# A router in plain fp32 with the turned rows as stationary data, the first expert's rows gathered in turned form, and the gates computed later

## The chip, the cores and the metric

The kernel runs on one core of one Trainium2 chip. The metric is the device time of one execution in microseconds (us); lower is better. TensorE multiplies matrices: a stationary tile is loaded (PEld in the profile), a moving one streams past it, and the result lands in PSUM. VectorE (DVE), ScalarE (ACT) and GpSimd (POOL) do elementwise work, SyncE (SP) issues most loads. Each engine takes its instructions in the order of the program; they wait for each other by semaphores.

## What is computed

Two decoder layers over 256 rows of 1024 numbers in fp32, each a token mixer (three kinds of attention) and a channel mixer. The channel mixer of the first layer is a dense SwiGLU, that of the second is a choice of 2 out of 8 experts for each row:

```python
def _moe(u, router_w, w_gate, w_up, w_down):
    logits = jnp.einsum('bsd,de->bse', u, router_w)
    top_val, top_idx = lax.top_k(logits, TOP_K)
    gates = jax.nn.softmax(top_val, axis=-1)
    combine = jnp.sum(jax.nn.one_hot(top_idx, N_EXPERTS) * gates[..., None], axis=-2)
    y = combine[..., 0:1] * _swiglu(u, w_gate[0], w_up[0], w_down[0])
    for e in range(1, N_EXPERTS):
        y = y + combine[..., e:e+1] * _swiglu(u, w_gate[e], w_up[e], w_down[e])
```

Here u is the normed row block (1024 wide), router_w is 1024 x 8, and each expert has a hidden width of 2816.

## The kernel before

The 256 rows are two blocks of 128. Every product in reduced form (fp32r) is done as three: each operand is split into a high part (a copy, on ScalarE) and a low part (a subtraction, on VectorE), and `three` (lines 1398 to 1400) multiplies high by high, high by low and low by high. Weights come in units of 128 x 2048 numbers (1 MB) through SP's queue into nine slots of `raw`; ScalarE makes `w_high` (line 562), VectorE `w_low` (line 895), each unit into one of three buffers. An expert has 11 steps of three units: two for gate and up, one for down. Program order on every engine is written out by hand; semaphores carry the dependences.

The stage that the change touches lies between the second token mixer and the first expert. Before the change it runs like this:

- `residual` (line 930) adds the mixer's result to a row block on VectorE; `sum_squares` (576) on ScalarE and `scale_of` (468, 471) on POOL give its scale; `norm` (906, VectorE) writes `rows`.
- `turn_block` (1381) turns a block with eight transposes into two PSUM banks; `split_block` copies them to `act_high` (583) and `act_low` (913).
- The router: 24 fp32r products of an 8-column weight with 256 moving columns into an 8 x 256 result; VectorE copies it (1247), TensorE turns it (1690), VectorE copies it again (1249).
- VectorE ranks the experts of each row (1252 to 1258, `chosen`), then computes the gates (1260 to 1268), with one Exp on ScalarE (811), after which ScalarE loads the table for SiLU (812). TensorE counts, for each row, how many earlier rows chose the same expert (1696 to 1700, `rank`).
- `make_take` (1284) builds a 0/1 matrix `take` that picks an expert's rows. `gather` (1717, 1718) multiplies it with `rows_high` and `rows_low`; `take_x` (823) copies the result to `x_rows`, `turn_x` (1727) turns it, `split_x` (828) and `low_x` (1291) split it into `act_high` and `act_low`.
- Then the first expert's gate-and-up products start, and ScalarE applies SiLU (751).

`keep_warm(n)` (1528) issues n products of a constant tile whose result nobody reads. For the other seven experts the gathering lies inside the loop over steps.

Of the kernel before, what the change touches and what calls it, by code (L numbers as in the profile page):

```python
# [19 lines left out]
F32 = mybir.dt.float32  # L20
# [15 lines left out]
def hybrid_trunk(nc, x, mix_norm, w_in, forget_bias, head_norm, w_out, ffn_norm,  # L36
# [35 lines left out]
    with ctx:  # L72
# [3 lines left out]
        def sem(name):  # L76
            return ctx.enter_context(nc.semaphore(name))
# [19 lines left out]
        small_high = sb("small_high", [P, KC, EXPERTS], F32R)  # L97
        small_low = sb("small_low", [P, KC, EXPERTS], F32R)
# [44 lines left out]
        logits_t = sb("logits_t", [EXPERTS, S], F32, ffn)  # L143
# [33 lines left out]
        router_high_done = sem("router_high_done")  # L177
        router_low_done = sem("router_low_done")
# [51 lines left out]
        logits_done = sem("logits_done")  # L230
# [11 lines left out]
        logits_turned = sem("logits_turned")  # L242
        logits_copied = sem("logits_copied")
# [312 lines left out]
        def _(act):  # L556
# [135 lines left out]

            def mix(layer):
# [36 lines left out]
                if layer == 0:  # L730
                    split_block(times + 2, 2, 0)
                sum_squares(2 * layer + 2, 1)
# [68 lines left out]
            act.wait_ge(router_loaded, 16)  # L801
            act.activation(small_high[:, :, :], small_raw[:, :, :], ACT.Copy).then_inc(router_high_done, 1)
# [4 lines left out]
            for t in range(TB):  # L807
                act.activation(rows_high[:, t, :], rows[:, t, :], ACT.Copy).then_inc(rows_high_done, 1)
            mix_high(1, MIX_UNITS + 2)
            act.wait_ge(shifted, 1)  # L810
            act.activation(gate[:, :, :], gate[:, :, :], ACT.Exp).then_inc(gate_exp, 1)
            act.preload_act_table_set("silu_and_others")

            def experts(number):
# [77 lines left out]
        def _(dve):  # L892
# [196 lines left out]

            def mix(layer):  # L1090
# [69 lines left out]
                if layer == 0:  # L1160
                    split_block(times + 2, 2, 0)
                    mix_low(layer, MIX_UNITS + 1)
                norm(2 * layer + 2, 3 * layer + 3, 1)
# [57 lines left out]
            def nothing():  # L1221
# [4 lines left out]
            dve.wait_ge(router_high_done, 1)  # L1226
            dve.tensor_tensor(small_low[:, :, :], small_raw[:, :, :], small_high[:, :, :].bitcast(F32),
                              ALU.subtract).then_inc(router_low_done, 1)
            ffn_steps(DENSE_BASE, 0, TB, DENSE_BASE % SPLITS, nothing, nothing, lambda i: mix_low(1, i))
            mix(1)  # L1230
            for t in range(TB):
                dve.wait_ge(rows_high_done, t + 1)
                dve.tensor_tensor(rows_low[:, t, :], rows[:, t, :], rows_high[:, t, :].bitcast(F32),
                                  ALU.subtract).then_inc(rows_low_done, 1)

# [3 lines left out]
            def chain(ins):  # L1239
# [7 lines left out]
            dve.tensor_copy(logits_t[:, :], bank(0)[0:E, 0:S]).then_inc(logits_copied, 1)  # L1247
            dve.wait_ge(logits_turned, 1)
# [11 lines left out]
            chain(dve.tensor_reduce(top[:, :], logits[:, :, :], AX_X, ALU.max))  # L1260
            dve.tensor_tensor(gate[:, :, :], logits[:, :, :], top[:, :].unsqueeze(2).to_broadcast([P, TB, E]),
                              ALU.subtract).then_inc(shifted, 1)
            dve.wait_ge(gate_exp, 1)
            dve.wait_ge(chosen_done, 1)
            chain(dve.tensor_tensor(gate[:, :, :], gate[:, :, :], chosen[:, :, :], ALU.mult))
            chain(dve.tensor_reduce(gate_sum[:, :], gate[:, :, :], AX_X, ALU.add))
            chain(dve.reciprocal(gate_sum[:, :], gate_sum[:, :]))
            chain(dve.tensor_tensor(gate[:, :, :], gate[:, :, :],
                                    gate_sum[:, :].unsqueeze(2).to_broadcast([P, TB, E]), ALU.mult))
# [3 lines left out]
            chain(dve.tensor_reduce(most[:, :], bank(5)[:, TB * E:(TB + 1) * E], AX_X, ALU.max))  # L1273
            dve.tensor_scalar(spill[:, :], most[:, :], float(slots), None, ALU.is_gt).then_inc(spill_done, 1)

            def experts(number):
# [11 lines left out]
                def low_x(n):  # L1288
                    for b, g in enumerate((1, 3)):
# [85 lines left out]
        def _(pe):  # L1375
# [149 lines left out]
            def keep_warm(count):  # L1525

                for _ in range(count):
                    pe.matmul(bank(7)[:, 0:P], ones[:, :], ones[:, :], start=True, stop=True)  # L1528
# [148 lines left out]
            for t in range(TB):  # L1677
                turn_block(6, 2, t)
            keep_warm(5)
            pe.wait_ge(act_low_done, 24)  # L1680
            pe.wait_ge(router_low_done, 1)
            E = EXPERTS
            for k in range(KC):
                ins = three(bank(0)[0:E, 0:S], small_high[:, k, :], small_low[:, k, :], act_high[:, k, :],
                            act_low[:, k, :], k == 0, k == KC - 1)
            ins.then_inc(logits_done, 1)
            keep_warm(4)
            pe.wait_ge(logits_copied, 1)
            for t in range(TB):
                ins = pe.transpose(bank(6)[:, E * t:E * (t + 1)], logits_t[:, t * P:(t + 1) * P], ident[0:E, 0:E])  # L1690
            ins.then_inc(logits_turned, 1)
            keep_warm(9)
# [11 lines left out]
            def experts(number):  # L1704
# [4 lines left out]

                def gather(n):  # L1710
# [9 lines left out]
                    for t in range(TB):  # L1720
                        ins = pe.transpose(bank(6)[:, t * P:(t + 1) * P], take[:, t, :].bitcast(F32), ident[:, :])
                    ins.then_inc(take_turned, 1)

                def turn_x(n):
                    pe.wait_ge(x_rows_done, n * 2 + 2)
# [3 lines left out]
                    ins.then_inc(x_turned, 1)  # L1729
# [61 lines left out]
```

## Time and profile before

| | |
|---|---|
| median of 3 runs | 1319.64 us (1319.1 to 1320.58) |
| the profiled execution | 1320.88 us, its span 1319.1 us |
| busy share of the span | TensorE 96%, weight load 81%, VectorE 75%, ScalarE 62%, POOL 4% |
| mean granted TensorE clock | 0.986 |
| products of lines 1398 to 1400 in the chain that ended last | 77% of the span |

The span goes from the first to the last instruction; the execution's own time has some launch and end around it. The granted clock is 1.00 at 2.4 GHz and 0.50 at 1.2 GHz. In a row of the time order, the first number is the start, the second the time from the start of the first instruction to the end of the last of a group, xN the count of records, and the square brackets give idle time of that engine just before and what ended it. A plain fp32 product has two records, an fp32r product one.

### The profile page before, as it was taken

The numbers are of one execution on the slowest core, as the hardware profiler recorded it, in microseconds if no ns is written. First come the engines' busy times: TensorE is split into PE (matmuls) and PEld (weight loads), VectorE is DVE, ScalarE is ACT, GpSimd is POOL, SyncE is SP. The second block draws the span as 40 slices with busy tenths as digits, with TensorE's granted clock in tenths as the row PEclk, the third lists the DMA queues.
The fourth block names the chain that finished last, engine by engine and source line by source line (L and its number), as shares of the span: only waits on it lengthen the run. The fifth ranks groups of instructions, "written<-read, shape, count | busy, mean of one in ns | idle before, by whom it ended". The sixth has DMA issues, their size and how long they took to land.

```text
span 1319.1 us, 18639 instructions
## 1 busy us (share of the span) xinstructions
PE 1266.5 (96%) x6328; PEld 1062.3 (81%) x6328; DVE 993.1 (75%) x952; ACT 818.4 (62%) x815; POOL 55.9 (4%) x98
## 2 busy tenths in 40 slices
PE   8998999999899889999999999999999999999996
PEld 7997778888689877888788788788788788788785
DVE  5757554444555666988988988988998988988986
ACT  4475444444346544777777777777777777777774
POOL 5100100000200100000000000000000000000000
PEclk9999999999899988999999999999999999999999
DMA  9842155557453243999999999999999999998991
GB/s 323 260 125 92 64 192 191 184 182 247 135 189 100 96 144 96 368 350 329 363 357 325 364 360 321 361 366 317 364 366 315 360 366 311 361 366 282 350 366 47
DMA packets 265867, 351.37 MB, mean 266 GB/s; under 512 B 11748, under 2 KB 230884, under 8 KB 265828
## 3 DMA queue, kind: packets, MB, share of 16 engines
q1 hardware_dynamic: 264820, 347.19, 78.4%
q0 software_dynamic: 1008, 3.67, 0.9%
q8 instruction: 24, 0.39, 0.1%
q14 instruction: 15, 0.12, 0.0%
HBM read 349.77 MB, written 1.05 MB: 266 GB/s over the span
## 4 chain that ended last, share of the span: by engine, by line
PE 86%; DVE 8%; issue 2%; ACT 2%; DMA 0%; POOL 0%; DVEq 0%; POOLq 0%; ACTq 0%
PE psum L1398 26%; PE psum L1400 26%; PE psum L1399 25%; DVE w_low L895 3%; PE psum L1637 2%; DVE resid L1301 1%; PE psum L1528 1%; PE psum L1425 1%; PE psum L1381 1%; PE psum L1717 1%; PE psum L1718 1%; PE psum L1727 1%; DVE rows L906 0%; DMA gain<-in_mix_norm 0%; PE psum L1463 0%
## 5 line engine op out<-in xcount | busy, mean ns | idle before, releaser
L895 DVE TENSOR_TENSOR w_low<-raw,w_high 128x2048 fp32r<-128x2048 f32 x329 | 752.6, 2292 | 174.1 <-ACT w_high L562 173.7
L562 ACT ACTIVATE w_high<-raw 128x2048 fp32r<-128x2048 f32 x329 | 628.9, 1914 | 129.2 <-PE psum L1400 128.8
L1398 PE MATMUL psum<-w_high,act_high 128*128 128x512 f32 x1008 | 406.1, 403 | 4.8 <-DVE act_low L913 3.3
L1400 PE MATMUL psum<-w_high,act_low 128*128 128x512 f32 x1008 | 396.1, 393 | 0.0
L1399 PE MATMUL psum<-w_low,act_high 128*128 128x512 f32 x1008 | 395.7, 393 | 0.0
L1398 PEld LDWEIGHTS psum<-w_high,act_high 128*128 128x128 f32 x1008 | 191.0, 190 | 44.0 <-DVE act_low L913 3.8
L1400 PEld LDWEIGHTS psum<-w_high,act_low 128*128 128x128 f32 x1008 | 190.8, 189 | 41.4
L1399 PEld LDWEIGHTS psum<-w_low,act_high 128*128 128x128 f32 x1008 | 191.4, 190 | 36.8
L1398 PE MATMUL psum<-w_high,hid_high 128*128 128x512 f32 x440 | 172.6, 392 | 2.5 <-DVE hid_low L1182 2.5
L1400 PE MATMUL psum<-w_high,hid_low 128*128 128x512 f32 x440 | 171.7, 390 | 0.0
L1399 PE MATMUL psum<-w_low,hid_high 128*128 128x512 f32 x440 | 171.3, 389 | 0.0
L755 ACT ACTIVATE hid_high<-psum 128x256 fp32r<-128x256 f32 (+1 forms) x99 | 40.4, 408 | 111.3 <-PE psum L1637 110.8
L751 ACT ACTIVATE gated<-psum 128x256 f32<-128x256 f32 (+1 forms) x99 | 40.5, 409 | 106.0 <-PE psum L1400 106.0
L1398 PEld LDWEIGHTS psum<-w_high,hid_high 128*128 128x128 f32 x440 | 82.6, 188 | 19.6 <-issue 2.9
L1400 PEld LDWEIGHTS psum<-w_high,hid_low 128*128 128x128 f32 x440 | 82.6, 188 | 17.2
L1399 PEld LDWEIGHTS psum<-w_low,hid_high 128*128 128x128 f32 x440 | 82.6, 188 | 16.6
L1398 PE MATMUL psum<-act_high,w_high 128*128 128x256 f32 x256 | 73.9, 289 | 0.0
L1400 PE MATMUL psum<-act_high,w_low 128*128 128x256 f32 x256 | 72.4, 283 | 0.0
L1399 PE MATMUL psum<-act_low,w_high 128*128 128x256 f32 x256 | 72.4, 283 | 0.0
L1182 DVE TENSOR_TENSOR hid_low<-psum,hid_high 128x256 fp32r<-128x256 f32 (+1 forms) x91 | 41.0, 451 | 28.2 <-ACT hid_high L755 28.2
L1177 DVE TENSOR_TENSOR hidden<-gated,psum 128x256 f32<-128x256 f32 (+1 forms) x91 | 40.6, 446 | 21.4 <-ACT gated L751 21.4
L1637 PE MATMUL psum<-ident,hidden 128*128 128x128 f32 x220 | 40.6, 274 | 10.7 <-DVE hidden L1177 9.7
(211 smaller groups left out, 932.0 us busy)
## 6 DMA issues: line engine op xcount, KB each, us to landing
raw<-in_moe_w_gate SPq DMA_DIRECT2D x176, 512.0 KB, 5.6
raw<-in_moe_w_up SPq DMA_DIRECT2D x176, 512.0 KB, 7.3
raw<-in_moe_w_down SPq DMA_DIRECT2D x88, 1024.0 KB, 7.4
raw<-in_w_in SPq DMA_DIRECT2D x24, 1024.0 KB, 9.0
raw<-in_dense_w_gate SPq DMA_DIRECT2D x22, 512.0 KB, 4.0
raw<-in_dense_w_up SPq DMA_DIRECT2D x22, 512.0 KB, 4.9
raw<-in_dense_w_down SPq DMA_DIRECT2D x11, 1024.0 KB, 4.9
raw<-in_w_out SPq DMA_DIRECT2D x8, 1024.0 KB, 5.6
```

The lines of the kernel that those rows point to most:

```text
L562: act.activation(w_high[:, split, :], raw[:, slot, :], ACT.Copy).then_inc(high_done, 1)
L751: act.activation(gated[:, 0:blocks, :], psum[:, 0:blocks, 0:256], ACT.Silu).then_inc(activated, 1)
L755: act.activation(hid_high[:, :, 0:blocks * P], bank(2)[:, 0:2 * blocks * P] .rearrange("p (c s) -> p c s", c=2), ACT.Copy).then_inc(hid_hi ...
L895: dve.tensor_tensor(w_low[:, split, :], raw[:, slot, :], w_high[:, split, :].bitcast(F32), ALU.subtract).then_inc(low_done, 1)
L1177: dve.tensor_tensor(hidden[:, 0:blocks, :], gated[:, 0:blocks, :], psum[:, 0:blocks, 256:512], ALU.mult).then_inc(hidden_done, 1)
L1182: dve.tensor_tensor(hid_low[:, :, 0:blocks * P], bank(2)[:, 0:2 * blocks * P].rearrange("p (c s) -> p c s", c=2), hid_high[:, :, 0:blocks ...
L1301: dve.scalar_tensor_tensor(r, bank(g), gate[:, t, bass.ds(e, 1)], r, ALU.mult, ALU.add)
L1381: ins = pe.transpose(bank(first_bank + 2 * t + j)[:, k * P:(k + 1) * P], rows[:, t, (4 * j + k) * P:(4 * j + k + 1) * P], ident[:, :])
L1398: pe.matmul(dst, lhs_high, rhs_high, start=first, stop=False)
L1399: pe.matmul(dst, lhs_high, rhs_low, start=False, stop=False)
L1400: return pe.matmul(dst, lhs_low, rhs_high, start=False, stop=last)
L1637: ins = pe.transpose(bank(2)[:, d0:d0 + P], hidden[:, t, c * P:(c + 1) * P], ident[:, :])
```

## The change

Three things are altered, all in the stage above.

1. The router is computed in plain fp32. ScalarE and VectorE each copy one of the two turned banks of a row block into `still_even` (a tile of the mixer that is free by then), and TensorE uses those as the stationary operand with `small_raw` (8 columns) moving: 16 products, whose result has rows on partitions already. The products of the first block come before the turning of the second. The high and low split of the router weight, the split of the turned rows, and the copy and turn of the logits are gone. The split of `rows` into `rows_high` and `rows_low` is spread over the stage.
2. For the first expert the gather has `rows_high` and `rows_low` as the stationary operand and `take` (128 columns) as the moving one, 32 products, so that the result is turned already. `x_turned` now counts halves, also in the loop.
3. The gate arithmetic, the count `most` and the flag `spill` go from before `make_take` to behind the third weight unit's `w_low`; ScalarE's Exp and table load go behind its split of x.

Names of semaphores aside, the core of the diff is, on ScalarE:

```diff
+            def turned_copy(t):
+                act.wait_ge(turned, 20 + 2 * t + 1)
+                act.activation(still_even[:, 0:4, t * P:(t + 1) * P], bank(2 + 2 * t)
+                               .rearrange("p (k s) -> p k s", k=4), ACT.Copy).then_inc(turned_by_act, 1)
+            def rows_split(t):
+                act.wait_ge(normed, NORMED[5] - TB + t + 1)
+                act.activation(rows_high[:, t, :], rows[:, t, :], ACT.Copy).then_inc(rows_high_done, 1)
...
+                rows_split(0)
                 sum_squares(2 * layer + 2, 1)
-                if layer:
-                    split_block(times + 2, 2, 0)
-                split_block(times + 2, 2, 1)
+                turned_copy(0)
+                turned_copy(1)
+                rows_split(1)
...
-                    act.wait_ge(gathered, n + 1)
+                    act.wait_ge(gathered, n - number)
...
                 def split_x(n):
-                    act.wait_ge(x_turned, n + 1)
                     for b, g in enumerate((1, 3)):
+                        act.wait_ge(x_turned, n * 2 + (b + 1))
...
-                take_x(n0)
                 split_x(n0)
+                if not number:
+                    act.wait_ge(shifted, 1)
+                    act.activation(gate[:, :, :], gate[:, :, :], ACT.Exp).then_inc(gate_exp, 1)
+                    act.preload_act_table_set("silu_and_others")
```

On VectorE:

```diff
+            def turned_copy(t):
+                dve.wait_ge(turned, 20 + 2 * t + 2)
+                dve.tensor_copy(still_even[:, 4:KC, t * P:(t + 1) * P], bank(3 + 2 * t)
+                                .rearrange("p (k s) -> p k s", k=4)).then_inc(turned_by_dve, 1)
...
+                rows_split(0)
+                turned_copy(0)
                 norm(2 * layer + 2, 3 * layer + 3, 1)
-                if layer:
-                    split_block(times + 2, 2, 0)
-                split_block(times + 2, 2, 1)
+                turned_copy(1)
...
                 make_take(0)
                 if not number:
                     mix_low(1, MIX_UNITS + 1)
+                low_x(n0)
+                if not number:
                     mix_low(1, MIX_UNITS + 2)
-                low_x(n0)
+                    gates()
```

On TensorE:

```diff
+            def route(t, part):
+                pe.wait_ge((turned_by_act, turned_by_dve)[part], t + 1)
+                for k in range(4 * part, 4 * part + 4):
+                    ins = pe.matmul(bank(6)[:, E * t:E * (t + 1)], still_even[:, k, t * P:(t + 1) * P], small_raw[:, k, :],
+                                    start=k == 0, stop=k == KC - 1)
+                return ins
+            turn_block(6, 2, 0)
+            keep_warm(9, 6)
+            pe.wait_ge(router_loaded, 16)
+            for part in range(2):
+                route(0, part)
+            turn_block(6, 2, 1)
+            route(1, 0)
+            route(1, 1).then_inc(logits_done, 1)
+            keep_warm(12)
...
+                def gather_turned(n):
+                    pe.wait_ge(take_done, n * 2 + 2)
+                    for k in range(KC):
+                        cs = slice(k * P, (k + 1) * P)
+                        dst = bank((1, 3)[k // 4])[:, (k % 4) * P:(k % 4 + 1) * P]
+                        for t in range(TB):
+                            pe.matmul(dst, rows_high[:, t, cs], take[:, t, :], start=t == 0, stop=False)
+                            ins = pe.matmul(dst, rows_low[:, t, cs], take[:, t, :], start=False, stop=t == TB - 1)
+                        if k % 4 == 3:
+                            ins.then_inc(x_turned, 1)
+                    turn_take()
...
-                gather(n0)
-                keep_warm(3)
-                turn_x(n0)
-                keep_warm(8)
+                gather_turned(n0)
+                pe.wait_ge(x_high_done, n0 * 2 + 1)
+                pe.wait_ge(x_low_done, n0 * 2 + 1)
+                gate_up_part(0, 0, unit0)
                 pe.wait_ge(x_high_done, n0 * 2 + 2)
                 pe.wait_ge(x_low_done, n0 * 2 + 2)
-                gate_up_part(0, 0, unit0)
                 gate_up_part(1, 1, unit0 + 1)
```

In the listings of program order below, a row is a line of code, an operation, its result and operands with the result's shape, and the semaphores that it waits for. ScalarE, from the split of the rows to the first SiLU (L562 is `w_high`, L828 the split of x, L751 the SiLU), before:

```order
L583 ACTIVATE act_high<-psum 128x4x128 [waits turned] x4
L808 ACTIVATE rows_high<-rows 128x1024 x2
L562 ACTIVATE w_high<-raw 128x2048 [waits used,unit_landed_3]
L811 ACTIVATE gate<-gate 128x16 [waits shifted]
L812 ACT_TABLE_LOAD
L823 ACTIVATE x_rows<-psum 128x512 [waits gathered]
```

The same place now (L557 is `w_high`, L830 the split of x, L760 the SiLU):

```order
L691 ACTIVATE still_even<-psum 128x4x128 [waits turned] x2
L696 ACTIVATE rows_high<-rows 128x1024 [waits normed]
L557 ACTIVATE w_high<-raw 128x2048 [waits used,unit_landed_3]
L830 ACTIVATE act_high<-psum 128x4x128 [waits x_turned] x2
L879 ACTIVATE gate<-gate 128x16 [waits shifted]
L880 ACT_TABLE_LOAD
L881 UNCONDITIONAL_BRANCH
L881 ISA
L556 ISA [waits unit_landed_4]
L557 ACTIVATE w_high<-raw 128x2048 [waits used]
```

The Exp and the table load have moved from ahead of the copies of the gathered rows to between the split of x and the next `w_high`. VectorE, from the rank copy to the first expert's product of SiLU and up, now (L1271 copies `rank`, L900 is `w_low`, L1304 the split of x):

```order
L1271 COPY rank<-psum 128x16 [waits ranked]
L1296 TENSOR_SCALAR take<-iota_row,rank,chosen 128x128 [waits route_chain]
L1296 TENSOR_SCALAR take<-iota_row,rank,chosen 128x128
L900 TENSOR_TENSOR w_low<-raw,w_high 128x2048 [waits high_done]
L1304 TENSOR_TENSOR act_low<-psum,act_high 128x4x128 [waits x_high_done] x2
L900 TENSOR_TENSOR w_low<-raw,w_high 128x2048 [waits high_done]
L1275 TENSOR_REDUCE top<-logits 128x2
L1276 TENSOR_TENSOR gate<-logits,top 128x16 [waits route_chain]
L1280 TENSOR_TENSOR gate<-gate,chosen 128x16 [waits chosen_done,gate_exp]
```

Before, lines 1260 to 1268 (the gates) stood ahead of the rank copy, and both `w_low` stood ahead of the split of x. TensorE at the router, now (L1396 is `turn_block`, L1543 `keep_warm`, L1698 the router):

```order
L1543 MATMUL psum<-ones 128x128 x9
L1698 MATMUL psum<-small_raw,still_even 128x8 [waits turned_by_act,router_loaded]
L1698 MATMUL psum<-small_raw,still_even 128x8 x3
L1698 MATMUL psum<-small_raw,still_even 128x8 [waits turned_by_dve]
L1698 MATMUL psum<-small_raw,still_even 128x8 x3
L1396 MATMUL psum<-ident,rows 128x128 [waits normed]
L1396 MATMUL psum<-ident,rows 128x128 x7
L1698 MATMUL psum<-small_raw,still_even 128x8 [waits turned_by_act]
L1698 MATMUL psum<-small_raw,still_even 128x8 x3
L1698 MATMUL psum<-small_raw,still_even 128x8 [waits turned_by_dve]
L1698 MATMUL psum<-small_raw,still_even 128x8 x3
L1543 MATMUL psum<-ones 128x128 x12
```

Before, both blocks were turned first, and the 24 products of the router came after them.

## Rows read from the trace of the kernel before

**Rows 1.** The page's chain that ended last, by engine.

```profile
PE 86%; DVE 8%; issue 2%; ACT 2%; DMA 0%; POOL 0%; DVEq 0%; POOLq 0%; ACTq 0%
```

**Rows 2.** Time order of TensorE in the stage: start, us, operation.

```profile
490.73 1.03 PE L1381 MATMUL psum<-ident,rows 128*128 128x128 f32 x8
495.68 1.97 PE L1381 MATMUL psum<-ident,rows 128*128 128x128 f32 x8 [3.91 <-DVE rows L906]
...
504.38 2.27 PE L1528 MATMUL psum<-ones 128*128 128x128 f32 x18
506.55 0.39 PE L1696 MATMUL psum<-chosen,before 128*128 128x8 f32 x2
...
507.69 1.58 PE L1528 MATMUL psum<-ones 128*128 128x128 f32 x12
509.06 0.50 PE L1717 MATMUL psum<-rows_high,take 128*128 128x512 f32 x1
...
515.50 0.47 PE L1398 MATMUL psum<-w_high,act_high 128*128 128x512 f32 x1 [0.27 <-issue]
```

**Rows 3.** Time order of VectorE in the stage.

```profile
490.93 1.28 DVE L930 TENSOR_TENSOR resid<-resid,psum 128x512 f32<-128x512 f32 x2 [0.73 <-PE psum L1400]
494.34 1.28 DVE L906 SCALAR_TENSOR_TENSOR rows<-resid,rstd,gain 128x1024 f32<-128x1024 f32 x1 [2.12 <-POOL rstd L471]
...
499.26 2.36 DVE L1233 TENSOR_TENSOR rows_low<-rows,rows_high 128x1024 fp32r<-128x1024 f32 x2 [0.25 <-ACT rows_high L808]
...
507.94 0.17 DVE L1272 COPY rank<-psum 128x16 f32<-128x16 f32 x1
...
508.92 4.48 DVE L895 TENSOR_TENSOR w_low<-raw,w_high 128x2048 fp32r<-128x2048 f32 x2
```

**Rows 4.** VectorE's groups by shape: count, busy us, mean ns, idle before.

```profile
L1116 DVE COPY v_rows<-psum 128x512 f32<-128x512 f32 x8 | 5.1, 680 | 0.0
```

**Rows 5.** Time order of ScalarE in the stage.

```profile
492.25 1.06 ACT L576 ACTIVATE rows<-resid 128x1024 f32<-128x1024 f32 x1 [2.07 <-DVE resid L930]
...
493.30 1.06 ACT L583 ACTIVATE act_high<-psum 128x512 fp32r<-128x512 f32 x2
496.83 0.60 ACT L583 ACTIVATE act_high<-psum 128x512 fp32r<-128x512 f32 x1 [2.46 <-PE psum L1381]
...
506.81 0.22 ACT L811 ACTIVATE gate<-gate 128x16 f32<-128x16 f32 x1 [4.84 <-DVE gate L1261]
507.04 1.28 ACT L812 ACT_TABLE_LOAD   x1
...
518.52 1.92 ACT L562 ACTIVATE w_high<-raw 128x2048 fp32r<-128x2048 f32 x1 [3.95 <-PE psum L1400]
521.32 0.38 ACT L751 ACTIVATE gated<-psum 128x256 f32<-128x256 f32 x1 [0.88 <-PE psum L1400]
...
533.86 1.92 ACT L562 ACTIVATE w_high<-raw 128x2048 fp32r<-128x2048 f32 x1 [0.56 <-PE psum L1400]
```

**Rows 6.** Time order of TensorE in the first mixer's attention: an fp32r product with 128 columns.

```profile
74.19 0.30 PE L1428 MATMUL psum<-forget_pair,pick 128*128 128x128 f32 x1
74.33 0.65 PE L1425 MATMUL psum<-flow_t,still_even 128*128 128x256 f32 x2
```

**Rows 7.** SP's queue in the stage; the page's DMA issues (KB, us to landing).

```profile
513.65 0.37 SPq L370 DMA_DIRECT2D raw<-in_moe_w_gate  x1
...
raw<-in_moe_w_up SPq DMA_DIRECT2D x176, 512.0 KB, 7.3
```

**Rows 8.** Time order of POOL: the same one-column operation at two places.

```profile
155.76 2.09 POOL L468 TENSOR_SCALAR ssq<-ssq 128x1 f32<-128x1 f32 x1 [4.70 <-ACT rows L576]
...
493.48 0.19 POOL L468 TENSOR_SCALAR ssq<-ssq 128x1 f32<-128x1 f32 x1 [4.60 <-ACT rows L576]
```

**Rows 9.** The clock: TensorE's last idle before it fell; the low stretch (granted clock third from last).

```profile
462.90 0.43 PE L1463 MATMUL psum<-v_rows,prob_t 128*128 128x64 f32 x2 [1.48 <-ACT prob_t L651]
...
463.90:470.60 6.70, 6.35 (x18) 5.29 (x19) 4.88 (x13) 1.36 (x4) 0.00 (x0) 0.50 0.52 160
```

More of the change, by code:

```diff
@@ L805, in _ @@
             mix(1)
-            for t in range(TB):
-                act.activation(rows_high[:, t, :], rows[:, t, :], ACT.Copy).then_inc(rows_high_done, 1)
             mix_high(1, MIX_UNITS + 2)
-            act.wait_ge(shifted, 1)
-            act.activation(gate[:, :, :], gate[:, :, :], ACT.Exp).then_inc(gate_exp, 1)
-            act.preload_act_table_set("silu_and_others")
             def experts(number):
@@ L1088, in attention, with rows_split @@
                 o_gain(1)
+            def turned_copy(t):
+                dve.wait_ge(turned, 20 + 2 * t + 2)
+                dve.tensor_copy(still_even[:, 4:KC, t * P:(t + 1) * P], bank(3 + 2 * t)
+                                .rearrange("p (k s) -> p k s", k=4)).then_inc(turned_by_dve, 1)
+            def rows_split(t):
+                dve.wait_ge(rows_high_done, t + 1)
+                dve.tensor_tensor(rows_low[:, t, :], rows[:, t, :], rows_high[:, t, :].bitcast(F32),
+                                  ALU.subtract).then_inc(rows_low_done, 1)
             def mix(layer):
@@ L1162, in mix @@
                     mix_low(layer, MIX_UNITS + 1)
+                    norm(2, 3, 1)
+                    split_block(times + 2, 2, 1)
+                    return
+                rows_split(0)
+                turned_copy(0)
                 norm(2 * layer + 2, 3 * layer + 3, 1)
-                if layer:
-                    split_block(times + 2, 2, 0)
-                split_block(times + 2, 2, 1)
+                turned_copy(1)
             def ffn_steps(base, first_step, blocks, split0, begun, x_part, following):
@@ L1258, in _, with gates @@
             dve.tensor_scalar(chosen[:, :, :], place[:, :, :], float(TOP_K), None, ALU.is_lt).then_inc(chosen_done, 1)
[L1260 to L1269, printed above, removed]
+            rows_split(1)
             dve.wait_ge(ranked, 1)
             chain(dve.tensor_copy(rank[:, :, :], bank(5)[:, 0:TB * E].rearrange("p (t e) -> p t e", t=TB)))
-            chain(dve.tensor_reduce(most[:, :], bank(5)[:, TB * E:(TB + 1) * E], AX_X, ALU.max))
-            dve.tensor_scalar(spill[:, :], most[:, :], float(slots), None, ALU.is_gt).then_inc(spill_done, 1)
+            def gates():
+                chain(dve.tensor_reduce(top[:, :], logits[:, :, :], AX_X, ALU.max))
+                dve.tensor_tensor(gate[:, :, :], logits[:, :, :], top[:, :].unsqueeze(2).to_broadcast([P, TB, E]),
+                                  ALU.subtract).then_inc(shifted, 1)
+                dve.wait_ge(gate_exp, 1)
+                dve.wait_ge(chosen_done, 1)
+                chain(dve.tensor_tensor(gate[:, :, :], gate[:, :, :], chosen[:, :, :], ALU.mult))
+                chain(dve.tensor_reduce(gate_sum[:, :], gate[:, :, :], AX_X, ALU.add))
+                chain(dve.reciprocal(gate_sum[:, :], gate_sum[:, :]))
+                chain(dve.tensor_tensor(gate[:, :, :], gate[:, :, :],
+                                        gate_sum[:, :].unsqueeze(2).to_broadcast([P, TB, E]), ALU.mult))
+                chain(dve.tensor_reduce(most[:, :], bank(5)[:, TB * E:(TB + 1) * E], AX_X, ALU.max))
+                dve.tensor_scalar(spill[:, :], most[:, :], float(slots), None, ALU.is_gt).then_inc(spill_done, 1)
             def experts(number):
@@ L1286, in make_take, with low_x @@
                                           ).then_inc(take_done, 1)
-                def low_x(n):
-                    for b, g in enumerate((1, 3)):
+                def low_x(n, halves=(0, 1)):
+                    for b in halves:
+                        g = (1, 3)[b]
                         dve.wait_ge(x_high_done, n * 2 + (b + 1))
@@ L1523, in out_part, with keep_warm @@
                     ins.then_inc(first_block_out, 1)
-            def keep_warm(count):
+            def keep_warm(count, where=7):
                 for _ in range(count):
-                    pe.matmul(bank(7)[:, 0:P], ones[:, :], ones[:, :], start=True, stop=True)
+                    pe.matmul(bank(where)[:, 0:P], ones[:, :], ones[:, :], start=True, stop=True)
             def start_stage(times, use, first_bank, part):
@@ L1708, in experts, with turn_take @@
                 gate_up_part = channel(1, split0)[1]
+                def turn_take():
+                    for t in range(TB):
+                        ins = pe.transpose(bank(6)[:, t * P:(t + 1) * P], take[:, t, :].bitcast(F32), ident[:, :])
+                    ins.then_inc(take_turned, 1)
                 def gather(n):
@@ L1719, in gather @@
                     ins.then_inc(gathered, 1)
-                    for t in range(TB):
-                        ins = pe.transpose(bank(6)[:, t * P:(t + 1) * P], take[:, t, :].bitcast(F32), ident[:, :])
-                    ins.then_inc(take_turned, 1)
+                    turn_take()
                 def turn_x(n):
-                    pe.wait_ge(x_rows_done, n * 2 + 2)
+                    pe.wait_ge(x_rows_done, (n - number) * 2)
                     for k in range(KC):
```

45 lines of the change are left out of this document (10 added, 35 removed).

## The prediction

> **What bounds the kernel now.** I read the chain of work that ended last first. 86% of it is TensorE [rows 1], and most of that is the dense and the expert products, which the change leaves alone. The edit sits in one stage: between the last product of the second token mixer and the first SiLU of the first expert. So the second view is the time order of that stage, engine by engine. On TensorE [rows 2] the reader is to see four pieces. The eight turning products of the first row block start at 490.73. Those of the second start at 495.68, after 3.91 us of waiting for VectorE's normed rows. The keep-warm run behind the router starts at 504.38, and the first expert's gather at 509.06. The first gate-and-up product starts at 515.50. ScalarE's SiLU behind it starts at 521.32 [rows 5]; after that TensorE goes from step to step, so a shift of this SiLU is a shift of the end. The stage from 490.73 to 521.32 is 30.59 us, and everything below is a new time table for it.
>
> Times are of the profiled execution: 1320.88 us, span 1319.1. The plain runs have a median of 1319.64, 1.24 below it. I take the saving off the median.
>
> **Prices.** Five rank products with a 128x128 fp32 stationary and 8 moving columns start at 506.55, and the keep-warm run behind them at 507.69 [rows 2]: 0.228 us each. Six keep-warm products then last until 509.06: again 0.228. Each shows as two records, so a pass is 0.114. The eight transposes at full clock occupy TensorE for about 0.91 (1.03 less the overlap of the last). The new router product has the form of the rank products, so sixteen of them at 0.228 are 3.65 us, in four groups of 0.91.
>
> **Router, first block.** The turning starts at 490.73 as before and ends at 491.64. Nine keep-warm products last to 493.69. ScalarE's turned copy cannot start before its square sum of block 1 is done; the copy that stood at that place began at 493.30 [rows 5] and took about 0.6, so 493.9. The rows_high split newly put ahead of the square sum (a pass over 128x1024, 1.06 like the square sum itself) fits into the 2.07 us that ScalarE waited there for the residual, so it costs nothing; without that cover it would cost its 1.06. VectorE now does rows_low (half of 2.36 us) and a copy (0.68 by the PSUM copy of equal shape) between the residual, which ends at 492.21, and the norm at 494.34 [rows 3, 4]: 1.9 into 2.1 us. The eight router products run from 493.95 to 495.77. The norm of block 1 ends at 494.34 + 1.28 = 495.62, so turning block 1 starts at 495.77 instead of 495.68.
>
> That fit has one danger, POOL. Its 1-element ssq takes 0.19 us at 493.48, but took 2.09 at 155.76, where VectorE was in a w_low subtraction, which reads two tiles from SBUF [rows 8]. rows_low is of that kind and should end at 493.37, 0.1 before ssq. So I charge 0, with 0.5 as the far end. The Trainium skill says the same of the cause ("GPSIMD Engine Reference", Specifications: SBUF interfaces shared with VectorE, contention when an instruction has two SBUF inputs); by that rule any overlap is paid whole, and by the row's margin there is none.
>
> **Router, second block.** Before, the clock was low here (the eight transposes took 1.97 instead of 1.03), and ScalarE's copy began at 496.83, 1.15 after the turning began [rows 2, 5]. At the full clock four transposes are 0.45 instead of about 0.88, so the copy runs from 496.49 to 497.09, VectorE's half to 497.6. Router products: 497.14 to 498.05 and 498.05 to 498.96. What goes: 24 products of 256 columns, the copy of the turned logits, two small transposes. Call the end S = 498.96; before it was 504.38. Gain here: 5.42.
>
> **S to the gather.** VectorE needs the same chain for `chosen`: the first rank product started 2.17 after S [rows 2]. Now 12 keep-warm products stand in front, 2.74, so TensorE is late by 0.57. Ranks 1.14, six keep-warm 1.37: gather at S + 5.25 = 504.21. VectorE, now without the gate arithmetic but with a second rows_low (1.2, behind `chosen`, done near S + 3.3), copies the ranks 0.25 after the last rank product and needs at most the 0.98 from there to w_low [rows 3]: S + 5.1, just inside. Gain at the gather: 4.85, 0.57 of the first gain given back.
>
> **Turned gather.** Before: 509.06 to 515.50, 6.44 us (gather, copy, turn, split). Now 32 products with 128 moving columns in fp32r, then two transposes of `take`. Such a product exists in the trace: forget_pair times pick [rows 6]. It starts at 74.19 and the next one at 74.33, 0.14. So it does not cost the 0.228 of fp32; the stationary load bounds it, 0.114 by the pass above. 32 x 0.114 + 0.22 = 3.87. Both splits of the first half (0.6 and 0.68 us) run under the second half, those of the second half under the first gate-and-up unit. w_low of the second unit (2.24) lies between `take` and the first split and ends near 506.2, before it. Gate-and-up starts at 508.08. Gain: 7.42. The far ends of the product are 0.06 and 0.228; I take 0.114 and keep 0.228 as a rival.
>
> **Gates computed later.** This is where part goes back. VectorE's queue is now: splits (to about 509.4), w_low of the third unit (2.24, to 511.6), maximum and subtraction (0.4, to 512.0). Only then can ScalarE run Exp (0.22) and load the SiLU table (1.28) [rows 5], to 513.55. Queued behind them are its next w_high (1.92), then the SiLU. Before, that w_high started 3.02 after gate-and-up began, in idle time, and the SiLU 5.82 after; now the w_high starts at 513.55 instead of 511.1 and the SiLU at 515.4 instead of 508.08 + 5.82 = 513.9. TensorE waits for that: 1.5 us lost. Between 1.0 and 2.0 by the spread of the chain; I take 1.5. The remaining gate arithmetic and spill flag are done before the SiLU's product needs VectorE.
>
> **Queues past it.** SP's loads wait for w_low. The load issued at 513.65 would come 2 us earlier, its reader (the w_high at 533.86, six units on [rows 5, 7]) 6 earlier; of 20 us between issue and reader 16 remain, and that size lands in 7.3. Costs 0. In the expert loop each half of x now has its own wait; ScalarE stood idle there and VectorE was the later one, so 0. The dropped router split in the dense stage fell into idle time: 0.
>
> **Sum.** 5.42 - 0.57 + 2.57 - 1.5 = 5.9 us. 1319.64 - 5.9 = 1313.7 (profiled: 1315.0, span 1313.2).
>
> **Rivals.**
> *The clock falls once.* The forecast holds 2.4 GHz throughout, with no idle above 0.5 us. But the granted clock fell at 463.9, where transposes and 64-column products had run with one idle of 1.48 us shortly before, and came back after 6.7 us [rows 9]. Our stretch from 493.7 to 499 is eight transposes and sixteen 8-column products, not much denser. A fall there costs 3.4 if it lasts as long (half of 6.7 us at 1.2 GHz), and 1.7 if the dense run lifts it in half that time, an estimate: 1315.4 to 1317.1. For the forecast: nine keep-warm products before and twelve behind. The Trainium skill ("TensorE: Matmul & The Clock Gate", Part 4: PE-mode transpose) says that transposes do not count as busy for the clock; no row here separates them, and by that rule this rival would be likelier than the forecast.
> *128 fp32r columns cost what fp32 costs.* 32 x 0.228 adds 3.65: 1317.4. Against it the 0.14 of rows 6.
> *Slower: the clock falls and the keep-warm runs don't bring it back before the gather.* From about 498 on all is doubled: router 0.95, keep-warm 2.74, ranks 1.14, keep-warm 1.37, gather 3.87, and up to 3 us of the first gate-and-up products, less the 1.5 of the SiLU, which then hides: 8.6 to 11.6 lost, 1322.3 to 1325.3. It decides once over 5.9 us are lost, so when the gather itself runs at 1.2 GHz. For it: the fall of rows 9 lasted 6.7 us. Against: a dense run of 12 stands right there.
>
> **How the numbers follow.** Forecast 0.52, one fall 0.28, dear columns 0.10, slower 0.10. A measurement tells about 0.2% from no change, 2.6 us: faster is below 1317.0. That takes the forecast and nearly all of the one fall, 0.78; within, 0.12; slower, 0.10. The range goes from 1312.4 (the SiLU term and the clearances all at their good ends) to 1317.6 (dear columns).
>
> **What would show it.** In the profile after: granted clock 1.00 from 490 to 515; sixteen router products at 0.228 each, the last one ending near 499.0; the gather at 504.2 with 0.114 per product; gate-and-up at 508.1; ScalarE's table load ending near 513.5, and TensorE waiting 1.5 us longer for the SiLU's product than before. The prediction is wrong if the clock shows 0.50 after 496, if the gather takes 7 us, or if the shift at the first SiLU does not reach the end of the span.

## The result and the profile after

The changed kernel takes 1316.99 us (median of 13 runs, 1315.74 to 1318.06), the kernel before 1319.59 beside it (13 runs, 1317.86 to 1320.67). The ratio is 0.998, 95% interval 0.9971 to 0.9988: faster by 2.6 us, inside the predicted range, but less than half of the 5.9 that the prediction worked out. The profiled execution took 1315.98, its span 1314.2.

TensorE's time order in the changed stage, which answers to [rows 2] (line 1396 turns a block, 1543 is `keep_warm`, 1698 the router, 1714 to 1718 the ranks, 1761 and 1762 the gather, 1413 gate-and-up):

```profile
488.84 1.03 PE L1396 MATMUL psum<-ident,rows 128*128 128x128 f32 x8
489.71 2.17 PE L1543 MATMUL psum<-ones 128*128 128x128 f32 x18
492.14 1.92 PE L1698 MATMUL psum<-small_raw,still_even 128*128 128x8 f32 x16 [0.25 <-ACT still_even L691]
493.92 1.07 PE L1396 MATMUL psum<-ident,rows 128*128 128x128 f32 x8
495.24 2.96 PE L1698 MATMUL psum<-small_raw,still_even 128*128 128x8 f32 x16 [0.25 <-ACT still_even L691]
498.06 5.17 PE L1543 MATMUL psum<-ones 128*128 128x128 f32 x24
503.06 0.29 PE L1714 MATMUL psum<-chosen,before 128*128 128x8 f32 x2
...
505.44 0.30 PE L1761 MATMUL psum<-take,rows_high 128*128 128x128 f32 x1
505.58 0.28 PE L1762 MATMUL psum<-take,rows_low 128*128 128x128 f32 x1
...
509.21 0.48 PE L1413 MATMUL psum<-w_high,act_high 128*128 128x512 f32 x1
...
517.31 0.44 PE L1652 MATMUL psum<-ident,hidden 128*128 128x128 f32 x2 [2.39 <-DVE hidden L1321]
```

The two router groups have the same sixteen records, but the first is 1.92 long and the second 2.96. The twelve keep-warm products behind it last 5.00, from 498.06 to 503.06, where 2.74 were forecast. The clock says why. Its columns, by stretch: length, busy time of each engine, granted clock (third from last), DMA share, GB/s.

```profile
488.80:495.90 7.10, 6.60 (x57) 6.15 (x55) 5.00 (x6) 3.55 (x6) 1.96 (x12) 1.00 0.23 75
496.00:502.60 6.60, 6.60 (x32) 6.60 (x32) 2.93 (x8) 1.93 (x2) 0.00 (x0) 0.50 0.13 48
502.80:509.20 6.40, 6.40 (x60) 6.40 (x60) 3.67 (x5) 0.60 (x1) 0.00 (x0) 1.00 0.08 19
```

The granted clock is at 0.50 (1.2 GHz) from 496.0 to 502.6, although TensorE was busy for 6.60 of the 7.10 us before. It is back just before the ranks, so the gather runs at full clock: 32 products between 505.44 and 509.05, 0.113 each. The same view of the kernel before shows that its stage had a low stretch too:

```profile
490.73:494.60 3.87, 1.03 (x9) 0.79 (x7) 1.55 (x3) 2.12 (x4) 0.74 (x2) 1.00 0.28 89
494.70:501.40 6.70, 5.72 (x27) 4.98 (x28) 5.65 (x7) 4.32 (x5) 1.22 (x10) 0.50 0.26 81
501.50:515.50 14.00, 13.45 (x106) 12.09 (x105) 9.95 (x24) 4.14 (x7) 0.00 (x0) 1.00 0.22 65
```

ScalarE at the end of the stage, which answers to the last part of [rows 5] (879 is the Exp, 557 `w_high`, 760 the SiLU), and what VectorE did ahead of its Exp (900 is the third `w_low`, 1275 the maximum, 1276 the subtraction):

```profile
513.09 0.22 ACT L879 ACTIVATE gate<-gate 128x16 f32<-128x16 f32 x1 [3.25 <-DVE gate L1276]
513.33 1.28 ACT L880 ACT_TABLE_LOAD   x1
514.62 1.91 ACT L557 ACTIVATE w_high<-raw 128x2048 fp32r<-128x2048 f32 x1
516.44 0.37 ACT L760 ACTIVATE gated<-psum 128x256 f32<-128x256 f32 x1
```

```profile
510.49 2.28 DVE L900 TENSOR_TENSOR w_low<-raw,w_high 128x2048 fp32r<-128x2048 f32 x1
512.69 0.16 DVE L1275 TENSOR_REDUCE top<-logits 128x2 f32<-128x16 f32 x1
512.88 0.17 DVE L1276 TENSOR_TENSOR gate<-logits,top 128x16 f32<-128x16 f32 x1
```

POOL's one-column operation of [rows 8], with VectorE's rows_low ahead of it:

```profile
490.24 1.22 DVE L1103 TENSOR_TENSOR rows_low<-rows,rows_high 128x1024 fp32r<-128x1024 f32 x1
```

```profile
491.60 0.19 POOL L463 TENSOR_SCALAR ssq<-ssq 128x1 f32<-128x1 f32 x1 [4.60 <-ACT rows L571]
```

The SiLU comes 7.23 behind the first gate-and-up product (before: 5.82), and TensorE waits 2.39 ahead of line 1652. Before, the same wait was 1.01:

```profile
522.22 0.44 PE L1637 MATMUL psum<-ident,hidden 128*128 128x128 f32 x2 [1.01 <-DVE hidden L1308]
```

From the SiLU to the end of the span it is 797.76 (1314.2 - 516.44), before 797.78: what the stage gains reaches the end whole. The page's chain, which answers to [rows 1], is almost unchanged:

```profile
PE 85%; DVE 8%; issue 3%; ACT 2%; DMA 0%; DVEq 0%; POOL 0%; POOLq 0%; ACTq 0%
```

From the first transpose to the SiLU the stage takes 27.60 instead of 30.59: 2.99 less. The two spans differ by 4.9, but 1.89 of that lies ahead of the stage, mostly in one low stretch near the start which the profiled execution of before had and that of after had not; here are both, before first:

```profile
9.90:13.20 3.30, 3.30 (x18) 3.30 (x16) 2.04 (x3) 2.86 (x3) 2.81 (x7) 0.50 1.05 407
```

```profile
9.90:13.20 3.30, 3.30 (x17) 3.30 (x16) 1.83 (x3) 2.61 (x3) 2.81 (x7) 1.00 1.05 406
```

The change doesn't touch that place, and it comes and goes: 7 of the 11 profiles of this text have it. So below I compare times counted from the stage's first transpose ("offsets"), which it does not disturb. The plain times carry it, so a difference of less than about 1 us between two medians is read with care.

### The profile page after: what moved, and what is told of

Same layout as the page of the kernel before. It is cut to its first block, busy times and chain, and to the rows that moved or that the text cites. A ratio compares the mean times of both kernels' runs of the same rounds, so it can differ in the third digit from the quotient of the medians.

```text
span 1314.2 us, 18649 instructions
## 1 busy us (share of the span) xinstructions
PE 1265.3 (96%) x6334; PEld 1064.0 (81%) x6334; DVE 990.5 (75%) x948; ACT 816.1 (62%) x810; POOL 56.4 (4%) x98
## 4 chain that ended last, share of the span: by engine, by line
PE 85%; DVE 8%; issue 3%; ACT 2%; DMA 0%; DVEq 0%; POOL 0%; POOLq 0%; ACTq 0%
PE psum L1413 26%; PE psum L1415 25%; PE psum L1414 25%; DVE w_low L900 3%; PE psum L1652 2%; DVE resid L1314 1%; PE psum L1543 1%; PE psum L1440 1%; PE psum L1396 0%; DMA gain<-in_mix_norm 0%; PE psum L1742 0%; PE psum L1741 0%; PE psum L1749 0%; ACT w_high L557 0%; ACT rows L571 0%
## 5 line engine op out<-in xcount | busy, mean ns | idle before, releaser
L900 DVE TENSOR_TENSOR w_low<-raw,w_high 128x2048 fp32r<-128x2048 f32 x329 | 752.6, 2292 | 172.8 <-ACT w_high L557 172.8
L557 ACT ACTIVATE w_high<-raw 128x2048 fp32r<-128x2048 f32 x329 | 629.0, 1915 | 123.3 <-PE psum L1415 123.1
L760 ACT ACTIVATE gated<-psum 128x256 f32<-128x256 f32 (+1 forms) x99 | 40.4, 408 | 105.1 <-PE psum L1415 105.1
```

The lines of the kernel that those rows point to most:

```text
L557: act.activation(w_high[:, split, :], raw[:, slot, :], ACT.Copy).then_inc(high_done, 1)
L760: act.activation(gated[:, 0:blocks, :], psum[:, 0:blocks, 0:256], ACT.Silu).then_inc(activated, 1)
L900: dve.tensor_tensor(w_low[:, split, :], raw[:, slot, :], w_high[:, split, :].bitcast(F32), ALU.subtract).then_inc(low_done, 1)
```

## The experiments

Theory: the change does to the work what the prediction said, but its router, 8 columns per product, lets the clock fall, which costs about 3 us; another 1.4 go to the late gates. Rivals: the steps themselves are worth less; the fall is chance, or comes from the transposes. The offsets of all profiles, where S is the start of the keep-warm run behind the router:

| | S, router done | ranks | gather | gate-and-up | SiLU | low clock in the stage | median us |
|---|---|---|---|---|---|---|---|
| before | 13.65 | 15.82 | 18.33 | 24.77 | 30.59 | yes | 1319.6 to 1320.2 |
| forecast | 8.23 | 10.97 | 13.48 | 17.35 | 24.67 | no | 1313.7 |
| after | 9.22 | 14.22 | 16.60 | 20.37 | 27.60 | yes | 1316.99 |
| changed_again | 9.27 | 14.22 | 16.60 | 20.36 | 27.59 | yes | 1317.10 |
| wide_router | 8.33 | 11.01 | 13.39 | 17.16 | 24.39 | no | 1314.63 |
| early_exp | 9.06 | 14.22 | 16.60 | 20.37 | 26.23 | yes | 1316.18 |
| wide_and_early | 8.34 | 11.01 | 13.39 | 17.16 | 23.00 | no | 1312.44 |
| rows_gather | 9.13 | 14.22 | 16.59 | 22.58 | 28.40 | yes | 1317.86 |
| early_old_gather | 9.12 | 14.22 | 16.59 | 22.58 | 28.42 | yes | 1317.20 |
| short_pad | 9.22 | 11.49 | 16.18 | 20.51 | 27.73 | yes, longer | 1316.29 |
| best_pad | 8.33 | 10.59 | 13.14 | 16.91 | 22.75 | no | 1312.49 |
| warm_before | 11.56 | 13.73 | 16.24 | 22.68 | 28.51 | no | 1318.37 |

**A wide router product.** The moving operand holds the 8 columns sixteen times, so 128 columns stream past each stationary tile; VectorE copies the first 8 of each result as before.

```diff
-                    ins = pe.matmul(bank(6)[:, E * t:E * (t + 1)], still_even[:, k, t * P:(t + 1) * P], small_raw[:, k, :],
+                    ins = pe.matmul(bank(6)[:, 128 * t:128 * (t + 1)].rearrange("p (r e) -> p r e", e=E),
+                                    still_even[:, k, t * P:(t + 1) * P],
+                                    small_raw[:, k, :].unsqueeze(1).to_broadcast([P, 16, E]),
```

> The changed kernel, with one edit: each router product streams sixteen copies of the 8 router columns (128 moving columns), of which one copy is read. By the clock theory (the products of 8 columns let the granted clock fall near 496, and the stretch that follows runs at 1.2 GHz) the clock stays at 1.00 through the stage, the twelve keep-warm products take 2.7 us instead of 5.0, and the median falls by about 2.9, from 1317.0 to about 1314.1. By the rival theory (the short waits between the pieces, or something other than the width of the products, lets the clock fall) it falls at the same place and the median stays at 1317.0.

It took 1314.63 (5 runs, ratio 0.9958, 0.9944 to 0.9972). TensorE's time order and its clock over the whole stage:

```profile
494.05 2.02 PE L1698 MATMUL psum<-small_raw,still_even 128*128 128x128 f32 x16 [0.25 <-ACT still_even L691]
495.91 1.03 PE L1396 MATMUL psum<-ident,rows 128*128 128x128 f32 x8
497.19 2.05 PE L1698 MATMUL psum<-small_raw,still_even 128*128 128x128 f32 x16 [0.25 <-ACT still_even L691]
499.08 2.84 PE L1543 MATMUL psum<-ones 128*128 128x128 f32 x24
501.76 0.29 PE L1716 MATMUL psum<-chosen,before 128*128 128x8 f32 x2
```

```profile
490.75:507.90 17.15, 16.65 (x147) 16.24 (x146) 11.59 (x19) 6.13 (x8) 1.95 (x12) 1.00 0.19 55
```

Sixteen times as many columns cost 0.08 more per block (start to next start 1.86 instead of 1.78), and the clock stays at 2.4 GHz from the first transpose to gate-and-up. Everything else is as before, transposes and waits too, so it is the router's narrow products on which the clock hangs here; and with it held, the SiLU stands at 24.39, 3.21 earlier than in the changed kernel and within 0.3 of the forecast. In the plain times 2.4 of it show (1316.99 - 1314.63).

**The gates early.** Maximum and subtraction move ahead of VectorE's second rows_low, and Exp and table load ahead of ScalarE's split of x; the second kernel does this and widens the router.

```diff
+                if not number:
+                    act.wait_ge(shifted, 1)
+                    act.activation(gate[:, :, :], gate[:, :, :], ACT.Exp).then_inc(gate_exp, 1)
+                    act.preload_act_table_set("silu_and_others")
                 split_x(n0)
-                if not number:
...
```

> The changed kernel, with the maximum, the subtraction, the Exp and the table load back ahead of the gather (the rest of the gate arithmetic stays late). By the theory that ScalarE's table load and Exp delay the first SiLU, the SiLU starts 5.8 us after the first gate-and-up product instead of 7.2, and the median falls by 1.4, to 1315.6. By the rival (TensorE would have waited there for something else, or the time is lost again in the first steps) the median stays within 0.5 of 1317.0. The clock falls as before in both.

> Both edits of the two runs beside it. If their causes are independent, the gains add: 2.9 + 1.4 = 4.3, to about 1312.7, faster than the kernel before by 0.5%. If one hides behind the other, 1314 or more.

They took 1316.18 (5 runs, 1314.31 to 1317.32, ratio 0.9964, 0.9951 to 0.9978) and 1312.44 (5 runs, 0.9942, 0.9928 to 0.9956). The median of the first is only 0.8 below that of the change, where 1.4 was expected; its runs spread too far to settle this, and the offsets have to. ScalarE in the second:

```profile
501.18 0.22 ACT L878 ACTIVATE gate<-gate 128x16 f32<-128x16 f32 x1 [1.72 <-DVE gate L1270]
501.41 1.28 ACT L879 ACT_TABLE_LOAD   x1
...
510.51 1.92 ACT L557 ACTIVATE w_high<-raw 128x2048 fp32r<-128x2048 f32 x1 [2.40 <-PE psum L1415]
513.32 0.38 ACT L760 ACTIVATE gated<-psum 128x256 f32<-128x256 f32 x1 [0.88 <-PE psum L1415]
```

The Exp and the table load now stand in idle time ahead of the gather, `w_high` is done before the products that the SiLU waits for, and the SiLU is 5.84 behind gate-and-up, as before the change. That is worth 1.37 to 1.39 with the clock low or held: the two causes add up. Both removed, the kernel is 7.8 us faster than the kernel before beside it (1320.22). Against the change it gains 4.60 in the offsets (27.60 - 23.00) and 4.55 in the medians (1316.99 - 1312.44), which were not taken side by side.

**The old gather.** The changed kernel with gather, copy, turn and split of the first expert as they were, once with late and once with early gates.

```diff
-                gather_turned(n0)
...
+                gather(n0)
+                keep_warm(3)
+                turn_x(n0)
+                keep_warm(8)
```

> The changed kernel with the old gather of the first expert (product, copy, turn, split), everything else as changed. By the prediction's term for the turned gather (2.57) the stretch from the gather to the first gate-and-up product takes 6.4 us instead of 3.8, and the median rises to about 1319.6, the time of the kernel before. By the rival that the turned gather only moved the wait (the split of x or w_low was late anyway), it rises by less than 1.

> The changed kernel with the gates early again (maximum and subtraction ahead of the second rows_low, Exp and table load ahead of the split of x) and with the old gather of the first expert (gather, copy, turn, split). Theory: the turned gather is worth 2.2 us at the gate-and-up products, and 1.4 of it were hidden by the late gates; with early gates all of it shows. So this kernel's first SiLU comes 5.8 us after gate-and-up and some 28.4 after the first transpose, 2.2 later than with early gates and turned gather (26.23): 1316.2 + 2.2 = 1318.4. Rival, that the turned gather is worth only the 0.8 to 0.9 us that the difference of the two times showed with late gates: 1317.0.

They took 1317.86 (11 runs, ratio 0.9982, 0.9973 to 0.9991) and 1317.20 (11 runs, the same ratio and interval). Gate-and-up comes 2.21 later than in the changed kernel in both. With late gates only 0.80 of that is left at the SiLU (28.40 against 27.60), since the old gather gives the late gates time to hide: the SiLU is then 5.82 behind gate-and-up, as before. With early gates 2.19 are left (28.42 against 26.23). So the term's size depends on the other edit. This is read from offsets. The plain medians of the early pair lie only 1.0 apart, with ranges that overlap; 1317.20 is nearer to the rival's 1317.0 than to the theory's 1318.4, so the times don't confirm the size. The rule of the sum "2.57 less 1.5" gives 1.07 for both edits together, 0.82 was measured (28.42 - 27.60).

**Less padding.** Five keep-warm products behind the router instead of twelve in the changed kernel; and nine and five instead of twelve and six in wide_and_early.

```diff
-            keep_warm(12)
+            keep_warm(5)
```

> The changed kernel with five keep-warm products behind the router instead of twelve. Theory A, the dense run of keep-warm products brings the clock back: the clock stays at 1.2 GHz past offset 13.8 (counted from the first transpose); five products take 2.3, the rank products start near offset 11.5 to 11.7 and take 2.3, the gather runs at least partly at half the clock, and gate-and-up starts at offset 20.4 to 23.0, no earlier than the 20.37 of the changed kernel: 1317.0 to 1319.6. Theory B, the low stretch has its length whatever TensorE does meanwhile, so the keep-warm products only cost their time: ranks at 11.6 to 13.9, six keep-warm products at full clock, gather at 15.3, gate-and-up at 19.1, 1.3 earlier: 1315.7.

> Router product with 128 moving columns (16 copies of the 8), gates early, and nine keep-warm products behind the router instead of twelve, five behind the ranks instead of six. The prediction's step says that TensorE reaches the rank products 0.57 later than VectorE needs, because of the twelve. So nine of them (2.05) are hidden by VectorE's chain of 2.17: ranks at offset 10.5 instead of 11.0, gather near 12.85 instead of 13.39, first SiLU near 22.5 instead of 23.0: 1312.4 - 0.5 = 1311.9. Rival: VectorE's second rows_low, which ends just before the rank copy, or the clock, takes it back: 1312.4 or more.

The clock of short_pad in the stage:

```profile
488.97:496.00 7.03, 6.53 (x57) 6.12 (x55) 5.00 (x6) 3.48 (x6) 1.95 (x12) 1.00 0.22 72
496.10:506.20 10.10, 10.10 (x48) 10.03 (x49) 5.92 (x12) 1.96 (x2) 0.00 (x0) 0.50 0.09 33
506.40:509.40 3.00, 3.00 (x29) 3.00 (x29) 0.69 (x1) 0.60 (x1) 0.00 (x0) 1.00 0.70 203
```

The low stretch lasts at least 10.1 us instead of 6.6 and reaches into the gather, as theory A has it: what stands behind the router decides when the clock returns. The ranks start 2.73 earlier, all is lost again by the gate-and-up products (20.51), and the SiLU is 0.14 later. The plain median (1316.29, 11 runs, 1315.12 to 1318.98) is 0.8 below that of changed_again, and not above as theory A had it; both have wide, overlapping ranges, so the times say only that the padding costs and brings about the same.

best_pad took 1312.49 (5 runs, ratio 0.9943, 0.9929 to 0.9956), as wide_and_early. Its ranks start 0.42 earlier, the gather 0.25. TensorE's order shows where the rest is:

```profile
501.83 0.37 PE L1720 MATMUL psum<-chosen,ones 128*128 128x8 f32 x2
502.34 1.38 PE L1543 MATMUL psum<-ones 128*128 128x128 f32 x10
```

The last rank product would be followed 0.22 later; it is 0.51. In between stands the wait for VectorE's second rows_low, which ends near 502.28:

```profile
501.06 1.22 DVE L1103 TENSOR_TENSOR rows_low<-rows,rows_high 128x1024 fp32r<-128x1024 f32 x1
```

The rival is right: VectorE is the next bound there.

**The kernel before, warmed.** Sixteen keep-warm products between the turning of the two blocks, where TensorE waited 3.91 [rows 2].

```diff
-            for t in range(TB):
-                turn_block(6, 2, t)
+            turn_block(6, 2, 0)
+            keep_warm(16, 6)
+            turn_block(6, 2, 1)
```

> The kernel before with one addition: sixteen keep-warm products (3.65 us at 0.228) between the turning of the first row block and that of the second, in the 3.91 us for which TensorE waited there. Nothing else is touched. Clock theory: the wait of 3.91 us is what brings the low clock of this stage in the kernel before; with it filled the clock stays at 2.4 GHz. Then the second block's copies come 0.4 to 0.5 earlier and the 24 router products take 2.74 instead of 3.75: the end of the router some 1.5 to 2.2 earlier, 1318.0 against 1320.0. So part of what the changed kernel gains could be had without it, and a low clock in the stage costs about 2 to 3 us in either kernel. Rival: the clock falls all the same, because of the transposes, or the products merely delay the second block: 1320.0 or more.

It took 1318.37 (11 runs) against 1319.93, ratio 0.9986 (0.9977 to 0.9995). No low stretch is left in its stage:

```profile
489.13:511.80 22.67, 21.33 (x173) 19.36 (x172) 17.25 (x32) 10.57 (x15) 1.95 (x12) 1.00 0.25 78
```

The SiLU stands at 28.51, 2.08 earlier than before. So the forecast's gain had two parts of different kinds: 2.08 from a clock that stays up, and 4.12 (28.51 - 24.39) from the new plan itself at full clock. The change delivers the second, less the 1.13 by which its own low stretch (3.21) is dearer than the old one (2.08): 4.12 - 1.13 = 2.99.

**The change once more.**

> The changed kernel once more, beside the three others on the same chip. Both theories: about 1317.0, 2 to 3 us below the kernel before. If the granted clock falls again 7.1 to 7.3 us after the first transpose of the stage, it is the stage's own pattern; if the time within the stage differs by over 1 us from the first look (first SiLU 27.60 us after that transpose), the fall is a matter of chance.

1317.10 (9 runs, ratio 0.9978, 0.9968 to 0.9988). The stage agrees with the first profile of the changed kernel to 0.01 at the SiLU, and the clock falls again some 7.1 after the first transpose; in all six profiles with 8-column router products it falls at 7.0 to 7.3: the fall is a property of the stage and not chance.

## Why the prediction was right in sign and wrong in size

**The step that failed** is "the forecast holds 2.4 GHz throughout", given a chance of 0.52 against 0.28 for "the clock falls once". The fall came where that rival put it, in the stretch of transposes and 8-column products. It cost 3.21 at the SiLU: 0.89 in the second router group and 2.32 in the keep-warm run. In offsets the sum 5.42 - 0.57 + 2.57 - 1.5 came out as 4.43 - 2.70 + 2.67 - 1.41 = 2.99, so the second term, S to the gather, is where most of it went. The rival had 1.7 to 3.4 for the fall and 1315.4 to 1317.1 for the time, and 1316.99 lies there; the stated range held because it reached over this rival, not because the sum was right. The argument against it was nine keep-warm products ahead and twelve behind; the nine did not keep the clock up, and the twelve are what its low stretch was paid in. [rows 9] spoke for the rival and were underrated.

**Router.** With the clock held (wide_router), S stands at 8.33 for 8.23 forecast; the copies, the eight products per block and the added split at no charge fit. But the 5.42 compared a stage at full clock with one that had 6.7 us at 1.2 GHz, and 2.08 of the whole gain hung on that difference.

**POOL.** The one-column operation took 0.19 at 491.60 in the changed kernel, with rows_low ending at 491.46: charged 0, and 0 it was. The Trainium skill ("GPSIMD Engine Reference", Specifications) names contention on the shared SBUF interfaces with VectorE instructions in a 2-port perf mode or with two SBUF inputs; the subtraction had ended and there was no delay, which agrees, but no run here had an overlap at this place. That an overlap would be "paid whole" rests on the row at 155.76 alone: that operation ended at 157.85, and VectorE's subtraction, in the kernel before, at 157.79:

```profile
155.51 2.28 DVE L895 TENSOR_TENSOR w_low<-raw,w_high 128x2048 fp32r<-128x2048 f32 x1
```

**S to the gather.** The ranks were to wait for twelve keep-warm products and not for VectorE: so it was (2.68 with the clock held, 2.74 forecast). That 0.57 were "given back" is true of TensorE, but best_pad recovers only 0.25 of them, since the second rows_low comes next.

**Turned gather.** 3.77 from gather to gate-and-up for 3.87 forecast; the rival of dear columns (0.228) is refuted by 0.113 per product. At gate-and-up it brings 2.21 instead of 2.57, because the old gather, run in the changed kernel, takes 5.99 (22.58 - 16.59) and not 6.44: with `x_turned` counted in halves ScalarE's split starts 0.69 behind the first turning product (511.18 - 510.49 in rows_gather) and not 1.13 (513.48 - 512.35 before). The sum had put this to the turned gather. The rows, before and then rows_gather:

```profile
512.35 1.09 PE L1727 MATMUL psum<-ident,x_rows 128*128 128x128 f32 x8 [0.29 <-ACT x_rows L823]
513.48 1.09 ACT L828 ACTIVATE act_high<-psum 128x512 fp32r<-128x512 f32 x2 [1.18 <-PE psum L1727]
```

```profile
510.49 1.09 PE L1750 MATMUL psum<-ident,x_rows 128*128 128x128 f32 x8 [0.29 <-ACT x_rows L825]
511.18 1.08 ACT L830 ACTIVATE act_high<-psum 128x512 fp32r<-128x512 f32 x2 [0.75 <-PE psum L1750]
```

**Gates later.** 1.41 lost (7.23 less 5.82) for 1.5 forecast, by the chain that was named: maximum behind the third `w_low`, Exp, table, `w_high`, SiLU. early_exp, which moves only the first part of this chain, has 5.86 again.

**The slower rival** needed the clock to stay low through the gather. In the changed kernel it returned at 502.7, 0.4 ahead of the ranks; in short_pad it did stay low into the gather, and there the seven products saved paid for it.

**Transposes and the clock.** wide_router has the same sixteen transposes in the same places and no fall, and warm_before has them too. The Trainium skill ("TensorE: Matmul & The Clock Gate", Part 4: PE-mode transpose) says that they don't count as busy for the clock in the same way; these runs neither contradict nor show that, but the transposes alone did not bring the clock down here.

## What to carry to other kernels

When a stage's new plan is worked out at full clock, look first whether the old stage ran at it, and book that part of the gain as a term of its own, which is lost again if the clock falls in the new stage too. Where products with a fresh stationary tile each cost nearly the same with 8 and with 128 moving columns (1.78 and 1.86 us per eight here), the moving operand can be widened, and here that held the clock. A gain on the front of a chain is worth its size only as far as the things that were hidden behind it (here Exp and table load) are moved ahead with it.

## What the runs showed of the hardware

- The granted clock fell from 1.00 to 0.50 while TensorE was busy for 6.60 of 7.10 us. Products with 8 moving columns and with 128 differ by only 0.08 us per eight, but the clock fell with the first and held with the second.
- At 1.2 GHz the same 8-column product took 0.43 instead of 0.22 to 0.23 (the rank products of short_pad against those of the changed kernel), so its price goes with TensorE's clock.
- The same code near the start (9.90 to 13.20) ran at 0.50 in some executions and at 1.00 in others, which moves the start of the stage by about 1.65 us, an estimate (half of the 3.3): the stage starts at 490.3 to 491.5 in the profiles that have it, and at 488.5 to 489.1 in those that don't.
